# Where the mLSTM score weights come from: a second broadcast matrix, or the one already built for the row maximum

## The chip, the cores and the metric

The kernel is one program on all 8 cores of a Trainium2 chip, written in Bass and timed as the device time, in microseconds, of the slowest core. Each core has one batch row of the prompt (2,048 tokens) and 16 of the 128 decode sequences (8 tokens each, 128 tokens in all). The weights are the same on every core, and the cores do not exchange data.

## The reference

One layer of a hybrid trunk. A token row is normalised and projected by one matrix (1024 x 3080) into u, v, q, k, v', o and eight gate values. Half of the mixer is a gated MLP over chunks of 128 tokens, the other half an mLSTM with four heads of 128. The part that matters here is the mLSTM's chunk:

```python
b = jnp.cumsum(lf, axis=-1)
g = b + m[..., None]
D = b[..., :, None] - b[..., None, :] + ig[..., None, :]
D = jnp.where(tril, D, -jnp.inf)
m_t = jnp.maximum(g, jnp.max(D, axis=-1))
w_intra = jnp.exp(D - m_t[..., None])
s = jnp.einsum('bhtd,bhsd->bhts', q, k) * w_intra
num = jnp.einsum('bhts,bhse->bhte', s, v) + w_inter[..., None] * jnp.einsum('bhtd,bhde->bhte', q, C)
```

`lf` is the log of a sigmoid of the forget gate, `m` the running maximum that the chunk before has left, `C` and `n` the state that it hands on. The mixer's two halves are joined, projected (1024 x 1024) and added to the residual. A squared-ReLU MLP with 4,096 hidden columns, a gated per-layer embedding and a final norm follow.

## The kernel before, in words

**Tiles and phases.** A core has 17 tiles of 128 tokens: 16 of the prompt and one, the sample tile, with the decode sequences. They run in two supergroups of 9 and 8 tiles; the sample tile is the fifth of the first. Each supergroup goes through phase A (the mixer), phase B (the MLP, with its weights in quarters) and phase C (embedding gate and final norm).

**The pipeline of phase A.** Five stages work on five tiles at a time: N (norm and transposes), P (the projections), P1 (the gated MLP and the mLSTM's gates), M1 (the mLSTM itself) and M2 (its norm and the output projection, called out-projection below). In iteration `it` of a supergroup, N works on tile `it`, P on `it-1`, P1 on `it-2`, M1 on `it-3`, M2 on `it-4`. So the first supergroup has five full iterations (4 to 8), in the last two of which the sample tile is in M1 and M2; the second has four (4 to 7). Behind them come one iteration without N, one without P and one with M1 and M2 alone.

**What sets the order.** A planner (`run_streams`, line 82) merges the stages' operations of an iteration into one fixed program for each engine. It takes next whichever stage's operation could start first by its own estimate of costs; a TensorE operation that would have to wait is put back by `PE_WAIT_MARGIN` (line 39, 3.5 us). Once the order is fixed, an engine runs its instructions in that order, and an instruction that waits holds everything behind it on its engine. Semaphores connect the engines.

**PSUM banks.** P uses banks 1 to 3, P1 bank 4 alone, M1 banks 5 and 6, M2 bank 7, N bank 0. P1 goes through its one bank step after step: transposes of q and k (copied out as QT by ScalarE and KT by VectorE), the position-mixing matmuls (WM), the transposes of their product YGM, the cumulative sum of the forget gates (a matmul with CM, 128x4), and the broadcast described next.

**The two broadcasts.** P1 ends with `aa`, the input gate less the cumulative gate, one value for each token and head. `bcast_rows` spreads it along rows: two small VectorE operations split it into two bf16 parts, POOL multiplies them onto an identity (DGA, 128x1024), and two matmuls with a matrix of ones give a 128x512 bank. VectorE adds the causal mask (PBIG, [t, s]) and takes the row maximum (`redmax`), from which the running maximum `mt` follows. M1 later does the same with `cc` = cumulative gate less `mt` (DGC, into BIG1, [s, t]), ScalarE takes exp of it with `aa` as bias, TensorE makes the scores as K Q^T ([s, t]) and VectorE multiplies both into STB, which is the stationary operand of the matmul with v'.

I call the two matmuls of P1's broadcast of `aa` "broadcast A" and those of M1's broadcast of `cc` "broadcast C". From one broadcast A to the next is one turn of the pipeline, and "iteration" below means that stretch.

All operations go through helpers, so the profile shows their lines: L323 matmul, L330 transpose, L421 ScalarE, L425 tensor_tensor, L433 tensor_scalar, L440 scalar_tensor_tensor, L447 copy, L456 reduction, L462 memset. Tile names are AR for the work arena (nearly everything in SBUF), SMALL for the per-token vectors, pb for PSUM banks, CM for the constant matrices, IDB for the identity, ONESB for the ones, CST for the mLSTM's state.

## Time and profile before

| | |
|---|---|
| median of the runs shown | 1352.41 us (1337.08 and 1367.75) |
| time of the profiled execution | 1340.24 us |
| its span, on the slowest core (core 6) | 1338.7 us; other cores from 1316.7 us |
| busy: TensorE (PE) | 985.2 us, 74% |
| busy: VectorE (DVE) | 612.7 us, 46% |
| busy: ScalarE (ACT) | 439.4 us, 33% |
| busy: GpSimd (POOL) | 331.4 us, 25% |
| phase A, about | 99 to 345 us and 791 to 1000 us |

The phases follow from the order of the instructions on each engine. Before 99 us the first supergroup waits for its weights. Busy shares are averages over phases with different limits, so the stretch that a change touches has to be looked at by itself.

### The profile page before, as it was taken

To read this page: it belongs to the slowest core of one execution; us is meant where nothing else is said; L and a number is where in the kernel's file an instruction comes from. 1 tells how busy PE (TensorE), PEld (TensorE's weight loads), DVE (VectorE), ACT (ScalarE), POOL (GpSimd) and SP (SyncE) were. 2 spreads that over 40 slices of the span, in tenths; PEclk is the share of its full clock that TensorE was granted. 3 is DMA by queue.
4 is the path that set the end of the run, shared out by engine and by line. 5 is a ranking of instruction groups with operands and counts; after the bars stand their busy time and mean duration, and the time that the engine had idled before them with its cause. 6 is when DMAs were issued, how large, how long until landed. Compare 5 with 4: busy or idle time off the path is not lost.

```text
span 1338.7 us, 16796 instructions; the slowest of 8 cores (1316.7 to 1338.7 us)
## 1 busy us (share of the span) xinstructions
PE 985.2 (74%) x5157; PEld 474.3 (35%) x5252; DVE 612.7 (46%) x1461; ACT 439.4 (33%) x941; POOL 331.4 (25%) x512
## 2 busy tenths in 40 slices
PE   0267777765379978999886387788445998999875
PEld 0123434432134534444433143343212443444432
DVE  1026665555245643333456246665542433333355
ACT  1135543442351201111265254554324211111264
POOL 3124454343131210000233034444422000000032
PEclk9988988876589989999989698888666999999987
DMA  7970006035296762600199500000733972500012
GB/s 134 224 99 1 1 10 62 3 44 83 63 139 129 121 148 31 96 1 0 24 180 182 169 1 1 1 1 1 106 44 62 152 123 33 96 1 1 12 64 83
DMA packets 82762, 91.28 MB, mean 68 GB/s; under 512 B 14450, under 2 KB 64754, under 8 KB 82674
## 3 DMA queue, kind: packets, MB, share of 16 engines
q0 software_dynamic: 53760, 61.90, 31.1%
q1 hardware_dynamic: 28914, 28.29, 7.4%
q8 instruction: 44, 0.72, 0.2%
q14 instruction: 44, 0.36, 0.1%
HBM read 133.96 MB, written 13.93 MB: 110 GB/s over the span
## 4 chain that ended last, share of the span: by engine, by line
PE 54%; DVE 11%; DMA 10%; ACT 8%; POOL 8%; issue 8%; SPq 0%; DVEq 0%; ACTq 0%; POOLq 0%
PE pb L323 52%; ACT AR L421 7%; DMA AR<-w_in 4%; DVE AR L425 4%; POOL AR L425 3%; PE pb L330 3%; DVE AR L440 2%; POOL SMALL L425 2%; DMA AR<-sC 2%; DVE SMALL L425 2%; DMA o_Cs<-AR 1%; DMA AR<-pp 1%; POOL SMALL L433 1%; POOL AR L310 1%; DVE CST L440 1%
## 5 line engine op out<-in xcount | busy, mean ns | idle before, releaser
L323 PE MATMUL pb<-AR 128*128 128x512 bf16 (+3 forms) x4116 | 892.4, 371 | 100.0 <-DVE AR L425 58.5
L323 PEld LDWEIGHTS pb<-AR 128*128 128x128 bf16 x4196 | 394.0, 102 | 550.6 <-issue 196.5
L421 ACT ACTIVATE AR<-pb 128x512 f32<-128x512 f32 (+4 forms) x347 | 187.1, 553 | 519.1 <-PE pb L323 456.0
L425 DVE TENSOR_TENSOR H<-H,pb 128x512 f32<-128x512 f32 x170 | 116.7, 686 | 203.3 <-PE pb L323 194.6
L330 PE MATMUL pb<-IDB,AR 128*128 128x128 bf16 x722 | 83.9, 246 | 146.6 <-ACT AR L421 90.2
L425 DVE TENSOR_TENSOR AR<-AR 128x512 bf16<-128x512 f32 (+3 forms) x180 | 113.0, 632 | 159.0 <-ACT AR L421 158.4
L433 POOL TENSOR_SCALAR SMALL<-SMALL 128x1 f32<-128x1 f32 (+1 forms) x102 | 23.8, 233 | 411.1 <-ACT AR L421 344.6
L330 PEld LDWEIGHTS pb<-IDB,AR 128*128 128x128 bf16 x722 | 58.5, 112 | 184.4 <-issue 175.6
L421 ACT ACTIVATE AR<-H 128x1024 bf16<-128x1024 f32 x68 | 71.6, 1053 | 115.0 <-POOL SMALL L462 63.6
L425 DVE TENSOR_TENSOR AR<-pb,GN 128x1024 bf16<-128x1024 bf16 x51 | 62.2, 1219 | 82.5 <-PE pb L330 82.5
L425 POOL TENSOR_TENSOR AR<-IDB,SMALLB 128x1024 bf16<-128x1024 bf16 x34 | 68.5, 2014 | 86.1 <-DVE SMALL L447 41.8
L421 ACT ACTIVATE AR<-H,SMALL 128x1024 bf16<-128x1024 f32 x51 | 58.4, 1146 | 61.6 <-POOL SMALL L462 40.8
L425 POOL TENSOR_TENSOR SMALL<-SMALL,NEGH 128x1 f32<-128x1 f32 (+1 forms) x102 | 70.3, 689 | 15.5 <-POOL SMALL L433 0.6
L421 ACT ACT_TABLE_LOAD x33 | 42.3, 1283 | 52.8 <-DVE AR L425 33.5
L323 PE MATMUL pb<-AR,ONESB 128*128 128x512 bf16 x53 | 21.5, 468 | 50.4 <-POOL AR L425 23.2
L425 DVE TENSOR_TENSOR SMALL<-SMALL 128x4 f32<-128x4 f32 x204 | 39.8, 195 | 40.9 <-POOL SMALL L425 16.8
L425 POOL TENSOR_TENSOR AR<-AR,RV 128x512 f32<-128x512 f32 x34 | 46.9, 1378 | 16.4 <-DVE AR L433 13.6
L310 POOL DMA_DIRECT2D AR<-w_in x14 | 12.6, 906 | 143.1 <-PE pb L323 127.3
L440 DVE SCALAR_TENSOR_TENSOR AR<-AR,pb 128x512 f32<-128x512 f32 x34 | 22.8, 683 | 47.8 <-ACT AR L421 26.0
L310 POOL DMA_DIRECT2D AR<-w_up x16 | 14.6, 920 | 114.9 <-PE pb L323 114.9
L421 ACT ACTIVATE SMALL<-SMALL 128x4 f32<-128x4 f32 x102 | 18.7, 202 | 57.3 <-DVE SMALL L425 29.2
L421 ACT ACTIVATE AR<-AR 128x128 f32<-128x128 f32 x68 | 20.9, 307 | 45.9 <-POOL SMALL L462 27.0
(75 smaller groups left out, 532.8 us busy)
## 6 DMA issues: line engine op xcount, KB each, us to landing
AR<-w_up POOLq DMA_DIRECT2D x16, 1024.0 KB, 16.4
AR<-w_down POOLq DMA_DIRECT2D x16, 1024.0 KB, 25.1
AR<-w_in POOLq DMA_DIRECT2D x12, 1024.0 KB, 33.8
y_p<-AR SPq DMA_DIRECT2D x16, 512.0 KB, 3.3
H<-xp SPq DMA_DIRECT2D x9, 512.0 KB, 10.4
AR<-w_out POOLq DMA_DIRECT2D x2, 2048.0 KB, 56.7
AR<-sC SPq DMA_DIRECT2D x8, 512.0 KB, 4.4
AR<-w_pg POOLq DMA_DIRECT2D x2, 2048.0 KB, 16.8
```

The costliest lines, as they stand in the source:

```text
L310: lambda e, out=out, in_=in_, sem=sem, kw=kw: e.dma_start(out=out, in_=in_, **kw).then_inc(sem, 16))
L323: ins = e.matmul(out, l, r, start=(i == 0), stop=(i == n - 1))
L330: return self.op("pe", lambda e: e.transpose(out, in_, ident), [in_, ident], [out], cost=0.14)
L421: return S.op("act", lambda e: e.activation(out=out, in_=in_, func=func, **kw), aps(in_, bias, scale), aps(out, accum))
L425: return S.op(eng, lambda e: e.tensor_tensor(out=out, in0=in0, in1=in1, op=op), [in0, in1], [out])
L433: return S.op(eng, lambda e: e.tensor_scalar(out=out, in0=in0, scalar1=s1, scalar2=s2, op0=op0, **kw), aps(in0, s1, s2), aps(out, accum))
L440: return S.op(eng, lambda e: e.scalar_tensor_tensor(out=out, in0=in0, scalar=scalar, in1=in1, op0=op0, op1=op1, **kw), aps(in0, scalar, in ...
```

## The change

The matrix of P1, PBIG = broadcast of `aa` plus mask in [t, s] layout, is kept in two buffers until the tile is in M1. There its exp is taken with a bias for each row, `negq` = -(the larger of the row maximum and the running maximum before), which equals the weight exp(D - m_t). Broadcast C, DGC and the second mask addition are gone. The scores are made as Q K^T in [t, s] layout, multiplied into SUN (bf16), and turned by four TensorE transposes into a bank of M1, from which ScalarE copies STB. The planner's margin goes from 3.5 to 2.0.

```diff
-PE_WAIT_MARGIN = 3.5
+PE_WAIT_MARGIN = 2.0
...
-            PBIG = A.f32(512, ("p (h s) -> p h s", dict(h=4)))
+            PBIG2 = [A.f32(512, ("p (h s) -> p h s", dict(h=4))) for _ in range(2)]
...
-            DGC = A.bf(1024, ("p (h s) -> p h s", dict(h=8)))
+            SUN = A.bf(512, ("p (h s) -> p h s", dict(h=4)))
...
                 bcast_rows(g % 5, 0, aa, DGA, ps_A)
+                PBIG = PBIG2[d2]
                 tt("dve", PBIG, ps_A.rearrange("p (h s) -> p h s", h=4),
                    CM[:, CM_MASK + ty, :].unsqueeze(1).to_broadcast([128, 4, 128]), ALU.add)
-                redmax(mx, PBIG)
-                tt("dve", mx, mx, bb, ALU.add)
+                cm = sm(136, 4)
+                redmax(cm, PBIG)
+                tt("dve", mx, cm, bb, ALU.add)
...
-                bC = bM1.next()
-                ps_C = PB[bC][:, :]
-                bcast_rows(g % 5, 8, cc, DGC, ps_C)
-                tt("dve", BIG1, ps_C.rearrange("p (h s) -> p h s", h=4),
-                   CM[:, CM_MASKT + ty, :].unsqueeze(1).to_broadcast([128, 4, 128]), ALU.add)
-                yield
+                cm = sm(136, 4); negq = sm(148, 4)
+                tt("dve", negq, cm, mprev, ALU.max)
+                ts("dve", negq, negq, -1.0, ALU.mult)
                 for h in range(4):
-                    act(BIG1[:, h, :], BIG1[:, h, :], AF.Exp, bias=aa[:, h:h + 1])
+                    act(BIG1[:, h, :], PBIG2[d2][:, h, :], AF.Exp, bias=negq[:, h:h + 1])
                 bsc = bM1.next()
-                ps_sc = PB[bsc][:, :].rearrange("p (h t) -> p h t", h=4)
+                ps_sc = PB[bsc][:, :].rearrange("p (h s) -> p h s", h=4)
                 for h in range(4):
-                    S.mm(ps_sc[:, h, :], [(KT[d2][:, h, :], QT[d2][:, h, :])])
-                tt("dve", STB, ps_sc, BIG1, ALU.mult)
+                    S.mm(ps_sc[:, h, :], [(QT[d2][:, h, :], KT[d2][:, h, :])])
+                tt("dve", SUN, ps_sc, BIG1, ALU.mult)
+                yield
+                btr = bM1.next()
+                for h in range(4):
+                    S.tr(PBB[btr][:, h * 128:(h + 1) * 128], SUN[:, h, :], IDB[:])
+                cp("act", STB, PBB[btr][:, 0:512].rearrange("p (h t) -> p h t", h=4))
```

The planner's order changes with it in every iteration of phase A. Phase B keeps its order, phase C nearly so, and the order of SyncE's transfers is the same. Three places, all in iteration 7 of the second supergroup; the number after pb is the PSUM bank.

TensorE, from the projection of v (bank 2) to the position-mixing matmuls. Before:

```order
L323 MATMUL pb2<-AR 128x512 x8
L330 MATMUL pb7<-IDB,AR 128x128 x4
L323 MATMUL pb3<-AR 128x512 x8
L323 MATMUL pb7<-AR 128x512 x8
L323 MATMUL pb6<-AR,ONESB 128x512 x2
L323 MATMUL pb1<-AR 128x512 x8
L323 MATMUL pb7<-AR 128x512 x8
L323 MATMUL pb5<-AR 128x128 x4
L323 MATMUL pb4<-AR,WM 128x128 x4
```

and with the change:

```order
L323 MATMUL pb2<-AR 128x512 x8
L323 MATMUL pb3<-AR 128x512 x8
L330 MATMUL pb7<-IDB,AR 128x128 x4
L323 MATMUL pb6<-AR 128x128 x4
L330 MATMUL pb0<-IDB,AR 128x128 x8
L323 MATMUL pb7<-AR 128x512 x8
L330 MATMUL pb5<-IDB,AR 128x128 x4
L323 MATMUL pb1<-AR 128x512 x8
L323 MATMUL pb7<-AR 128x512 x8
L323 MATMUL pb6<-AR 128x129
L323 MATMUL pb5<-AR 128x129
L323 MATMUL pb6<-AR 128x129
L323 MATMUL pb5<-AR 128x129
L323 MATMUL pb4<-AR,WM 128x128 x4
```

The scores (four 128x128, bank 5 before, 6 now) have moved from behind the out-projection (bank 7, its two halves of eight) to ahead of it; the transposes of SUN (bank 5) stand between its halves, and the matmuls with v' (128x129) ahead of WM.

ScalarE, from the copy of QT (bank 4) to that of q (bank 1, its second use). Before:

```order
L421 ACTIVATE AR<-pb4 128x512
L421 ACTIVATE AR<-pb1 128x512
L421 ACTIVATE AR<-pb2 128x512
L421 ACTIVATE AR<-pb7 128x512
L421 ACTIVATE AR<-pb3 128x512
L421 ACTIVATE AR<-AR,SMALL 128x128 x4
L421 ACTIVATE AR<-pb1 128x512
```

and with the change:

```order
L421 ACTIVATE AR<-pb4 128x512
L421 ACTIVATE SMALL<-SMALL 128x4 x2
L421 ACTIVATE AR<-AR,SMALL 128x128 x4
L421 ACTIVATE AR<-pb1 128x512
L421 ACTIVATE AR<-pb2 128x512
L421 ACTIVATE AR<-pb3 128x512
L421 ACTIVATE AR<-pb7 128x512
L421 ACTIVATE AR<-pb5 128x512
L421 ACTIVATE AR<-pb1 128x512
```

The four exps of the score weights (AR,SMALL) now stand ahead of the three activations of the projections (banks 1, 2, 3: gelu of u and v, tanh of o), and the copy of YT (bank 7), which the out-projection reads, behind all of them.

VectorE, from M1's numerator copies (128x2x129) to the split of `aa`. Before:

```order
L425 TENSOR_TENSOR SMALL<-SMALL,RV 128x4 x2
L447 COPY AR<-pb 128x2x129 x2
L447 CAST AR<-pb 128x4x128
L433 TENSOR_SCALAR SMALL<-pb 128x4
L425 TENSOR_TENSOR SMALL<-SMALL 128x4
L447 CAST SMALLB<-SMALL 128x4
L425 TENSOR_TENSOR SMALLB<-SMALL,SMALLB 128x4
L447 COPY SMALL<-pb 128x8
L425 TENSOR_TENSOR AR<-AR 128x516
L440 SCALAR_TENSOR_TENSOR CST<-CST,SMALL,pb 128x129 x4
```

and with the change:

```order
L447 COPY AR<-pb 128x2x129 x2
L440 SCALAR_TENSOR_TENSOR AR<-pb,GN,AR 128x128 x4
L425 TENSOR_TENSOR AR<-AR 128x516
L440 SCALAR_TENSOR_TENSOR CST<-CST,SMALL,pb 128x129 x4
L425 TENSOR_TENSOR SMALL<-SMALL,RV 128x4 x2
L447 CAST AR<-pb 128x4x128
L447 COPY MRUN<-SMALL 128x4
L447 COPY SMALL<-pb 128x8
L433 TENSOR_SCALAR SMALL<-pb 128x4
L425 TENSOR_TENSOR SMALL<-SMALL 128x4
L447 CAST SMALLB<-SMALL 128x4
L425 TENSOR_TENSOR SMALLB<-SMALL,SMALLB 128x4
```

The two operations that prepare P1's gates (SMALL,RV) stood first; now they stand behind M1's state update (CST), and so does the gates' cumulative sum, which needs them.

## Rows read from the trace of the kernel before

**Rows 1.** The page: granted TensorE clock, 40 slices of the span, tenths.

```profile
PEclk9988988876589989999989698888666999999987
```

**Rows 2.** Windows: us, busy of PE, PEld, DVE, ACT, POOL, PEclk, DMA share, GB/s.

```profile
121.80:199.30 77.50, 61.62 (x367) 31.48 (x373) 51.39 (x171) 41.54 (x105) 35.72 (x45) 0.92 0.02 5
199.30:345.00 145.70, 94.43 (x519) 47.70 (x526) 78.86 (x281) 54.18 (x157) 59.57 (x73) 0.77 0.36 48
813.60:915.60 102.00, 85.37 (x488) 42.83 (x496) 65.95 (x227) 55.78 (x140) 47.72 (x59) 0.88 0.00 1
915.60:1000.00 84.40, 45.45 (x217) 21.16 (x221) 44.87 (x160) 26.46 (x87) 31.43 (x39) 0.68 0.40 57
891.10:915.60 24.50, 20.62 (x122) 10.23 (x124) 16.17 (x58) 13.79 (x35) 12.01 (x16) 0.92 0.00 1
```

**Rows 3.** TensorE's timeline, iteration 7: start, us, instruction xcount, [idle before <-releaser].

```profile
891.49 0.63 PE L323 MATMUL pb<-AR,ONESB 128*128 128x512 bf16 x1 [2.74 <-DVE AR L425]
...
895.69 0.55 PE L330 MATMUL pb<-IDB,AR 128*128 128x128 bf16 x7
...
899.02 3.62 PE L323 MATMUL pb<-AR 128*128 128x512 bf16 x16
902.47 0.59 PE L323 MATMUL pb<-AR,ONESB 128*128 128x512 bf16 x2
...
906.85 0.38 PE L323 MATMUL pb<-AR,WM 128*128 128x128 bf16 x4
...
911.42 0.33 PE L323 MATMUL pb<-SMALL,CM 128*128 128x4 f32 x2
...
916.04 0.63 PE L323 MATMUL pb<-AR,ONESB 128*128 128x512 bf16 x1 [2.73 <-DVE AR L425]
...
923.51 6.18 PE L323 MATMUL pb<-AR 128*128 128x512 bf16 x16
```

**Rows 4.** TensorE's timeline, iteration 4 of the second supergroup.

```profile
831.00 0.38 PE L323 MATMUL pb<-AR,WM 128*128 128x128 bf16 x4 [2.15 <-POOL AR L447]
831.22 3.85 PE L323 MATMUL pb<-AR 128*128 128x512 bf16 x19
```

**Rows 5.** ScalarE's timeline, iteration 7 of the second supergroup.

```profile
896.55 0.58 ACT L421 ACTIVATE AR<-pb 128x512 bf16<-128x512 bf16 x1
897.15 1.28 ACT L421 ACT_TABLE_LOAD   x1
898.44 1.57 ACT L421 ACTIVATE AR<-pb 128x512 bf16<-128x512 f32 x3
...
905.99 1.28 ACT L421 ACTIVATE AR<-AR,SMALL 128x128 f32<-128x128 f32 x4
...
909.55 0.52 ACT L421 ACTIVATE SMALL<-SMALL 128x4 f32<-128x4 f32 x2
```

**Rows 6.** POOL's timeline, ahead of and in iteration 7 of the second supergroup.

```profile
888.62 2.35 POOL L425 TENSOR_TENSOR AR<-IDB,SMALLB 128x1024 bf16<-128x1024 bf16 x1 [2.25 <-DVE SMALL L447]
...
899.31 1.89 POOL L425 TENSOR_TENSOR AR<-IDB,SMALLB 128x1024 bf16<-128x1024 bf16 x1 [2.00 <-DVE SMALLB L425]
901.29 0.19 POOL L433 TENSOR_SCALAR SMALL<-SMALL 128x1 f32<-128x1 f32 x1
```

**Rows 7.** VectorE's timeline, iteration 7 of the second supergroup.

```profile
909.69 0.23 DVE L425 TENSOR_TENSOR SMALL<-SMALL,RV 128x4 f32<-128x4 f32 x2
...
913.68 1.12 DVE L440 SCALAR_TENSOR_TENSOR CST<-CST,SMALL,pb 128x129 f32<-128x129 f32 x4
```

**Rows 8.** Groups of instructions: xcount | busy, mean ns of one | idle before, releasers.

```profile
L425 POOL TENSOR_TENSOR AR<-IDB,SMALLB 128x1024 bf16<-128x1024 bf16 x34 | 68.5, 2014 | 86.1 <-DVE SMALL L447 41.8 <-DVE SMALLB L425 35.8 <-DVE SMALL L453 8.5
L425 DVE TENSOR_TENSOR AR<-pb,CM 128x512 f32<-128x512 f32 x34 | 23.4, 687 | 21.0 <-PE pb L323 20.8
```

**Rows 9.** The page's costliest groups, columns as in rows 8: the TensorE transposes.

```profile
L330 PE MATMUL pb<-IDB,AR 128*128 128x128 bf16 x722 | 83.9, 246 | 146.6 <-ACT AR L421 90.2
```

More of the change, by code:

```diff
@@ L832, in stage_M1 @@
                 yield
-                bC = bM1.next()
-                ps_C = PB[bC][:, :]
-                bcast_rows(g % 5, 8, cc, DGC, ps_C)
-                tt("dve", BIG1, ps_C.rearrange("p (h s) -> p h s", h=4),
-                   CM[:, CM_MASKT + ty, :].unsqueeze(1).to_broadcast([128, 4, 128]), ALU.add)
+                cm = sm(136, 4); negq = sm(148, 4)
[3 more added lines that the diff above has]
+                    act(BIG1[:, h, :], PBIG2[d2][:, h, :], AF.Exp, bias=negq[:, h:h + 1])
+                bsc = bM1.next()
+                ps_sc = PB[bsc][:, :].rearrange("p (h s) -> p h s", h=4)
+                for h in range(4):
+                    S.mm(ps_sc[:, h, :], [(QT[d2][:, h, :], KT[d2][:, h, :])])
+                tt("dve", SUN, ps_sc, BIG1, ALU.mult)
                 yield
+                btr = bM1.next()
                 for h in range(4):
-                    act(BIG1[:, h, :], BIG1[:, h, :], AF.Exp, bias=aa[:, h:h + 1])
-                bsc = bM1.next()
-                ps_sc = PB[bsc][:, :].rearrange("p (h t) -> p h t", h=4)
-                for h in range(4):
-                    S.mm(ps_sc[:, h, :], [(KT[d2][:, h, :], QT[d2][:, h, :])])
-                tt("dve", STB, ps_sc, BIG1, ALU.mult)
+                    S.tr(PBB[btr][:, h * 128:(h + 1) * 128], SUN[:, h, :], IDB[:])
+                cp("act", STB, PBB[btr][:, 0:512].rearrange("p (h t) -> p h t", h=4))
                 yield
```

## The prediction

> **What bounds the kernel now.** The page's busy shares come first: TensorE works 74% of the span and no other engine half of it, and the clock row shows where TensorE does not get its full rate [rows 1]. That average hides phase A, which alone is changed, so I read windows of phase A next [rows 2]. The full iterations, those in which all five stages have a tile, fill 77.5 us of the first supergroup (three iterations) and 102.0 us of the second (four): seven of them, 179.5 us, 25.6 us each. The two iterations in which the sample tile is in M1 and M2, and the ends of the pipelines, are in the 145.7 and the 84.4 us windows. The last window is a single full iteration, 24.5 us, with TensorE 20.6, VectorE 16.2, ScalarE 13.8 and POOL 12.0 us busy: no engine is full, so the turn is held by a chain.
>
> TensorE's timeline of that iteration shows the chain [rows 3]. Broadcast A stands at 891.49 and again at 916.04, each with 2.7 us of idle in front, and the position-mixing matmuls at 906.85 and the cumulative sum at 911.42 lie between. P1 has one PSUM bank, so these steps of one tile cannot overlap those of the next, and the turn is the sum of three legs. One matmul of each broadcast pair lacks its record; POOL's product before the first ends at 888.62 + 2.35 = 890.97 [rows 6], so I count from 891.1. The legs are 15.75 us to the mixing matmuls, 4.57 to the cumulative sum, and 4.2 to the next broadcast. Between the first two, TensorE is the busy engine; the third is a latency through VectorE and POOL. Broadcast C, which the change removes, is in the first leg: its two matmuls at 902.47 follow 3.62 us of matmuls without an idle gap. TensorE never waited for it here.
>
> **The change part by part.** Removed, for each of 17 tiles, is half of what the grouped rows count for 34 [rows 8]: one POOL product of 2.0 us, one mask addition of 0.69 on VectorE, and two matmuls of 0.59 together [rows 3]. Added are four transposes, one ScalarE copy of a 128x512 bank at about 0.58 [rows 5], and two 128x4 VectorE operations, which replace the two of the split. The scores, their product and the exps keep their sizes.
>
> The transposes: seven of them took 0.55 us in a run of their own [rows 3], so four are about 0.3. Their mean duration is 246 ns each [rows 9], which is a pipeline's length and would give 1.0 if they did not overlap. I take 0.3, because the row in rows 3 is this very shape back to back. The Trainium skill (TensorE: Matmul & The Clock Gate, section "Part 4: PE-mode transpose") gives about 275 ns for one inside a kernel, close to the 246 of the trace as a duration; priced by it, the four would be an estimated 1.1 us, 0.8 more in each tile, and the sum below would be some 13 us higher.
>
> If only this direct work counted, TensorE would gain 0.3 us a tile and nothing else would be on the path. But the orders in the section on the change move more than that, and I walk the new order with the rows' durations, leg by leg.
>
> Leg one. Before, ScalarE ended the QT copy at 897.13, 6.0 us after the broadcast, loaded a table (1.28) and ran the three operations of 1.57 whose last is the YT copy: 900.0, or 8.9 after the broadcast [rows 5]. TensorE needs YT for the out-projection, after the projections, and its 16 matmuls at 899.02 (eight of the o-projection, eight of the out-projection) run through without a gap [rows 3]: it did not wait. With the change, QT and the two small exps end at about 6.3. The four score exps (1.28 [rows 5]) now follow at once, to 7.6; then the table load, to 8.9; gelu, gelu and tanh (1.57), to 10.4; and only then YT, to 11.0. TensorE's work ahead of the out-projection is the o-projection, which now starts straight behind v's, and short transposes and scores; it arrives at about 9.5. So it waits 1.5 us for ScalarE, a wait that is new. From 11.0 on come half the out-projection (1.73, eight of the row's 16 at 3.46), four transposes (0.3), the q-projection and the other half (3.46) and four small matmuls (0.45): the mixing matmuls start at 16.9 instead of 15.75, **+1.1 us**. What they wait for on POOL's side comes earlier, not later: POOL's product for broadcast C ended at 901.20 and the gated MLP's rstd waited behind it until 901.29 [rows 6]; that relief, up to 0.9, is not on the path.
>
> Leg two. Before, the gates' two additions ran on VectorE at 909.69 for 0.23, ahead of the state update of 1.12 at 913.68 [rows 7], and their two ScalarE steps (0.52 [rows 5]) were done before TensorE came to the cumulative sum. With the change they stand behind the state update, which needs M1's last matmuls. From 16.9: four mixing matmuls 0.25, 16 projection matmuls (3.46) with the four of the old state between them (0.3), then the four of the new state 0.6, the state update 1.12, the additions 0.23 and ScalarE 0.5. That makes 6.45 instead of 4.57, **+1.9 us**.
>
> Leg three. Before, 4.2 us: VectorE's copy of v' between, four small operations, and POOL's product at 2.35 [rows 6]. With the change nothing of M1 is in between, and I take POOL's product at 1.89, the shorter of the two durations that it shows there [rows 6], since VectorE's wide operations of M1 are now done before it starts. That gives 3.4, **-0.8 us**.
>
> Sum for a full iteration: 24.5 + 1.1 + 1.9 - 0.8 = 26.7. Seven such are 186.9 against 179.5, so +7.4. What is queued behind the new waits: on TensorE the q-projection, and behind the cumulative sum the transposes that serve N; both belong to stages with slack in the turn. Before the pipeline is full, I count nothing. In the sample's two iterations M1 and M2 wait for loads of the state, so nothing there either. In the last three iterations of each supergroup there are fewer projections, gelus and norms, so the YT copy is early again and the shorter M1 shows: M1 loses 2.0 + 0.69 + 0.59 and gains 0.3 + 0.58 in latency, at most 2.4 each; since M2's chain runs beside it I take 0.7, 0.4 and 0.8, twice, which is -3.8. Phases B and C: zero, their orders stand. Together +3.6, on the profiled execution's 1340.24: **1344 us**. That execution lies 12 us under the median of the two runs shown, which are 2.3% apart; the forecast is for a run like the profiled one. A change under 2%, 27 us, would not be told from none.
>
> **The rivals.** Slower, through the clock. In iteration 7's sequel TensorE idles twice for a wait and the 16 matmuls behind it take 6.18 us at 923.51 instead of 3.62 at 899.02 [rows 3]: 2.6 us more in one group, 0.39 us a matmul against 0.23, so for most of the group the clock was at its lower level, 1.2 GHz. Windows with more idle show less clock: 0.92 at 79% TensorE busy, 0.77 at 65% and 0.68 at 54% [rows 2]. The change puts a 1.5 us wait into the middle of an iteration and lengthens another. If that pulls down one group of 16 in each of the some 13 iterations that have projections or out-projections beside M1, it adds 34: **1378**. It decides from about nine iterations on (3.6 + 9 x 2.6 = 27). Against it: a wait of 2.15 us on TensorE was followed by 19 matmuls in 3.85 us, at full rate [rows 4]. Chance 0.22.
>
> Faster. The planner's walk may be pessimistic where mine is: if ScalarE's four exps fill time in which it waited anyway and the gates' additions run earlier than M1's update in time, waits vanish and POOL's and VectorE's relief shows. Then an iteration goes down towards TensorE's own work: 24.5 less 3.3 of idle is 21.2, less 0.3 of direct work, plus 1.3 of latency that no order hides, 22.2. That is 2.4 in each of 13 iterations: -31, **1309**. For it speaks that broadcast C was the longest chain in M1; against it, that TensorE never stood waiting for it in rows 3. Chance 0.24.
>
> Transposes at their full duration: 4 x 0.246 instead of 0.3 on M1's path is 0.7 a tile, +12: **1356**. The back-to-back row speaks against it, so its chance is 0.03. (The Trainium skill's page TensorE: Matmul & The Clock Gate, "Part 4: PE-mode transpose", is the rule for it.)
>
> The change does nothing: broadcast C was hidden, and the waits that I walk in are absorbed by the 2.7 us in front of broadcast A, so that the turn stays 24.5: **1340**, chance 0.05.
>
> **How the numbers follow.** My forecast has 0.46, with a range of its own from 1330 to 1358 (legs one and two are uncertain by about a microsecond each, over seven to thirteen iterations). The range for 8 in 10 reaches to both outer rivals, 1308 to 1378. Faster by over 2% takes the faster rival and leaves a little for it short of the bound: 0.23. Slower by over 2% is the clock: 0.22. Within: 0.55.
>
> **What would show it.** In the changed kernel's trace: the out-projection's first half waits about 1.5 us, released by ScalarE; the cumulative sum comes 6.4 us after the mixing matmuls and waits for ScalarE's gates; broadcast A follows it after 3.4 us; a full iteration takes 26.7; POOL's product on the identity is there 17 times and lasts 1.9. If the iteration is under 24, legs one and two failed; if it is over 28 at a granted clock under 0.8, the clock rival holds.

## The result, and the profile after

The changed kernel takes 1364.3 us (median of 11 runs) against 1336.97 us (median of 10): **2.1% slower**, ratio 1.0212 with a 95% interval from 1.0189 to 1.0235, which has 2% inside it. The medians are of all runs, while the ratios leave out those in which the cores of one die show a lower granted clock and take longer (1407.6 us in one run of the change). The forecast was 1344 us, within 2%; the time lies inside the range of 1308 to 1378 us, on the side of the slower rival, but not for its reason.

The page of the changed kernel, busy times and granted clock:

```profile
PE 983.9 (72%) x5286; PEld 474.0 (35%) x5286; DVE 599.9 (44%) x1444; ACT 450.3 (33%) x958; POOL 296.3 (22%) x495
PEclk9987888786679989999998698888766999999988
```

and two of its groups, which answer to [rows 8, 9]:

```profile
L330 PE MATMUL pb<-IDB,AR 128*128 128x128 bf16 x790 | 90.0, 244 | 145.2 <-ACT AR L421 92.8
...
L425 POOL TENSOR_TENSOR AR<-IDB,SMALLB 128x1024 bf16<-128x1024 bf16 x17 | 32.6, 1920 | 49.2 <-DVE SMALLB L425 33.3
```

The change does what it says: 17 products fewer on POOL, 68 transposes more on TensorE, and less busy time on TensorE, VectorE and POOL altogether (a little more on ScalarE). The time is longer because the engines wait more: in the seven full iterations, as a mean over the cores, TensorE was busy for 147.2 us and idle for 31.6 before, and is busy for 143.5 and idle for 47.6 now. Windows of the same stretches as [rows 2] (its slowest core is core 1):

```profile
129.10:211.20 82.10, 61.95 (x378) 31.95 (x378) 48.80 (x168) 43.85 (x108) 29.18 (x42) 0.87 0.02 4
211.20:360.60 149.40, 92.25 (x538) 47.55 (x538) 74.68 (x275) 58.77 (x164) 49.40 (x67) 0.77 0.36 47
829.10:938.20 109.10, 82.36 (x504) 42.33 (x504) 65.14 (x224) 58.46 (x144) 38.87 (x57) 0.88 0.00 1
938.20:1022.60 84.40, 44.44 (x231) 21.73 (x232) 40.12 (x155) 27.98 (x90) 25.23 (x35) 0.70 0.44 61
911.00:938.20 27.20, 20.57 (x126) 10.55 (x126) 16.27 (x56) 14.61 (x36) 9.70 (x14) 0.88 0.00 1
```

The full iteration in the last of these windows takes 27.2 us, with TensorE as busy as before (20.57 us, 20.62 before). All seven are alike now, 27.2 to 27.5 us as means over the cores; before they ran from 23.9 to 28.1. Its timeline on TensorE answers to [rows 3]:

```profile
911.10 1.01 PE L323 MATMUL pb<-AR,ONESB 128*128 128x512 bf16 x2 [3.26 <-POOL SMALL L462]
911.91 3.62 PE L323 MATMUL pb<-AR 128*128 128x512 bf16 x8
...
916.18 3.62 PE L323 MATMUL pb<-AR 128*128 128x512 bf16 x16
...
919.98 0.38 PE L323 MATMUL pb<-AR 128*128 128x128 bf16 x4
...
922.02 1.89 PE L323 MATMUL pb<-AR 128*128 128x512 bf16 x8 [1.21 <-ACT AR L421]
923.74 0.39 PE L330 MATMUL pb<-IDB,AR 128*128 128x128 bf16 x4
...
928.15 0.38 PE L323 MATMUL pb<-AR,WM 128*128 128x128 bf16 x4
...
934.71 0.35 PE L323 MATMUL pb<-SMALL,CM 128*128 128x4 f32 x2 [1.85 <-ACT SMALL L421]
...
938.33 1.01 PE L323 MATMUL pb<-AR,ONESB 128*128 128x512 bf16 x2 [3.26 <-POOL SMALL L462]
```

Legs of 17.05, 6.56 and 3.62 us, where 16.9, 6.45 and 3.4 were forecast (15.75, 4.57 and 4.2 before). The out-projection at 922.02 waits 1.21 us for ScalarE, the cumulative sum at 934.71 waits 1.85 us for the gates. On ScalarE, the exps (917.22), the table load, and the four activations whose last is the YT copy stand as the order had them, to 921.9; the gates' two steps run at 934.06:

```profile
917.22 1.28 ACT L421 ACTIVATE AR<-AR,SMALL 128x128 f32<-128x128 f32 x4
918.51 1.28 ACT L421 ACT_TABLE_LOAD   x1
919.81 2.06 ACT L421 ACTIVATE AR<-pb 128x512 bf16<-128x512 f32 x4
...
934.06 0.50 ACT L421 ACTIVATE SMALL<-SMALL 128x4 f32<-128x4 f32 x2 [0.69 <-DVE SMALL L425]
```

The other iterations come from POOL's products for broadcast A: from the end of one to the end of the next is an iteration. The table has sums of the means over the eight cores of each profiled run. "First" are the two first iterations with M1, "full" the seven, "sample" the two with the sample tile in M1 and M2, "last" the four without N or without P.

| kernel | first | full | sample | last | time against before |
|---|---|---|---|---|---|
| before | 44.7 | 178.9 | 62.7 | 109.4 | |
| the change | 53.7 | 191.1 | 66.6 | 109.9 | 1.0212 (1.0189 to 1.0235) |
| margin 3.5 | 53.5 | 191.0 | 66.6 | 109.6 | |
| before, margin 2.0 | 44.6 | 179.2 | 62.8 | 109.8 | 0.9992 (0.9974 to 1.0011) |
| gates first | 52.0 | 187.3 | 66.2 | 110.8 | 1.0159 (1.013 to 1.0187) |
| exps behind YT | 60.1 | 201.1 | 67.0 | 115.3 | 1.0355 (1.0314 to 1.0395) |
| gates and state update | 49.8 | 186.1 | 66.7 | 107.9 | 1.0129 (1.0091 to 1.0167) |
| both, and exps behind YT | 56.7 | 195.3 | 68.1 | 113.8 | 1.0324 (1.0289 to 1.036) |
| no transposes | 53.4 | 190.7 | 67.1 | 110.2 | 1.0262 (1.0223 to 1.0301) |
| YT first | 53.3 | 190.7 | 67.0 | 110.0 | 1.0166 (1.0135 to 1.0197) |
| first iteration | 50.6 | 191.6 | 66.3 | 110.6 | 1.0181 (1.0148 to 1.0214) |
| state load first | 53.4 | 191.2 | 61.4 | 109.9 | 1.0172 (1.014 to 1.0204) |
| five moves | 49.2 | 185.5 | 62.6 | 108.8 | 1.0086 (1.0055 to 1.0117) |
| scores held | 44.6 | 174.7 | 65.0 | 112.6 | 1.0097 (1.0059 to 1.0135) |
| held, and first iteration | 45.0 | 173.9 | 65.3 | 112.5 | 1.0083 (1.0054 to 1.0111) |
| held where full | 44.7 | 175.0 | 60.9 | 110.4 | 1.002 (1.0003 to 1.0038) |
| held, first supergroup's end too | 44.5 | 175.2 | 61.1 | 113.1 | 1.0021 (1.0005 to 1.0036) |
| held up to iteration 6 | 44.6 | 174.2 | 60.9 | 104.3 | 0.9956 (0.994 to 0.9973) |
| held up to iteration 5 | 44.7 | 176.3 | 61.0 | 103.5 | 0.9959 (0.9942 to 0.9976) |

So the change lost 12.2 us in the full iterations (7.4 forecast), 9.0 in the two first (none forecast), 3.9 with the sample tile (none) and 0.5 in the four last. The forecast gain of 3.8 was for six iterations, the third of each supergroup behind its last broadcast A; from there to the end of phase A the change gained 2.2 us (76.0 before, 73.7 after, both supergroups together). The means of the cores' whole spans differ by 26.9 us (1329.9 and 1356.8). The remaining 3.5 us lie outside phase A: 6.2 more behind its end in the second supergroup, and 2.7 less elsewhere. Where those 6.2 come from no run settles: the kernel before with margin 2.0 has nearly all of them too (332.2 us there, against 332.3 with the change and 326.0 before) at an unchanged time, so they do not need the new data path, and kernels with one and the same order there differ by 3.1 (331.6 with the state's load first, 334.7 without transposes).

What happens in the first iterations, on TensorE, VectorE and POOL, in the second supergroup. Before, where broadcast A stands at 791.52:

```profile
799.78 0.55 DVE L433 TENSOR_SCALAR AR<-AR,SMALL 128x512 f32<-128x512 f32 x1 [1.16 <-POOL SMALL L425]
804.75 0.39 PE L323 MATMUL pb<-AR,WM 128*128 128x128 bf16 x4
```

and with the change, where it stands at 802.64:

```profile
820.39 0.22 PE L323 MATMUL pb<-AR,WM 128*128 128x128 bf16 x1 [1.85 <-POOL AR L447]
```

```profile
812.65 0.69 DVE L440 SCALAR_TENSOR_TENSOR AR<-AR,MLGH 128x512 bf16<-128x512 f32 x1 [1.33 <-ACT AR L421]
813.26 0.54 DVE L433 TENSOR_SCALAR AR<-AR,SMALL 128x512 f32<-128x512 f32 x1
```

```profile
813.95 1.27 POOL L425 TENSOR_TENSOR AR<-AR,RV 128x512 f32<-128x512 f32 x1 [1.59 <-DVE SMALL L425]
...
816.95 1.05 POOL L425 TENSOR_TENSOR AR<-AR,SMALL 128x516 bf16<-128x516 bf16 x1 [1.74 <-ACT SMALL L421]
817.96 1.27 POOL L425 TENSOR_TENSOR AR<-AR,RV 128x512 f32<-128x512 f32 x1
```

The mixing matmuls wait for POOL's layer norm and come 17.7 us after the broadcast instead of 13.2; from there to the next broadcast both kernels take 8.8, so all of the loss is ahead of them. VectorE's gate of o (MLGH) waits for the tanh, which the exps and the load have delayed, and the layer norm's subtraction (813.26) is queued behind it; on POOL the weighting of v' stands in the middle of the layer norm and waits for an exp behind the second table load.

With the sample tile it is a transfer, on POOL and TensorE. Before:

```profile
226.96 1.90 POOL L425 TENSOR_TENSOR AR<-IDB,SMALLB 128x1024 bf16<-128x1024 bf16 x1 [1.82 <-DVE SMALL L447]
228.80 1.25 POOL L310 DMA_DIRECT2D AR<-sC  x1
```

```profile
235.54 1.71 PE L323 MATMUL pb<-AR 128*128 128x129 bf16 x16 [1.40 <-DMA AR<-sC]
```

and with the change:

```profile
239.00 1.89 POOL L425 TENSOR_TENSOR AR<-IDB,SMALLB 128x1024 bf16<-128x1024 bf16 x1 [7.39 <-DVE SMALLB L425]
240.84 1.25 POOL L310 DMA_DIRECT2D AR<-sC  x1
```

```profile
248.03 1.89 PE L323 MATMUL pb<-AR 128*128 128x129 bf16 x16 [6.40 <-DMA AR<-sC]
```

POOL waits 7.39 us for the split of aa instead of 1.82, the load of the last head's states is queued behind in both kernels, and TensorE then waits 6.40 us for it instead of 1.40.

### The profile page after: what moved, and what is told of

Same layout as the page of the kernel before. It is cut to its first block, busy times and chain, and to the rows that moved or that the text cites. A ratio compares the mean times of both kernels' runs of the same rounds, so it can differ in the third digit from the quotient of the medians.

```text
span 1361.4 us, 16868 instructions; the slowest of 8 cores (1353.2 to 1361.4 us)
## 1 busy us (share of the span) xinstructions
PE 983.9 (72%) x5286; PEld 474.0 (35%) x5286; DVE 599.9 (44%) x1444; ACT 450.3 (33%) x958; POOL 296.3 (22%) x495
## 4 chain that ended last, share of the span: by engine, by line
PE 56%; DVE 11%; ACT 9%; DMA 8%; POOL 7%; issue 7%; SPq 1%; DVEq 0%; ACTq 0%; POOLq 0%
PE pb L323 54%; ACT AR L421 8%; DMA AR<-w_in 4%; DVE AR L425 4%; POOL AR L425 3%; PE pb L330 3%; DVE AR L440 2%; POOL SMALL L425 2%; DMA AR<-sC 2%; DVE SMALL L425 1%; DMA o_Cs<-AR 1%; POOL AR L310 1%; DVE CST L440 1%; DVE H L425 1%; ACT SMALL L421 1%
## 5 line engine op out<-in xcount | busy, mean ns | idle before, releaser
L323 PE MATMUL pb<-AR 128*128 128x512 bf16 (+2 forms) x4196 | 899.3, 370 | 116.3 <-DVE AR L425 60.9
L421 ACT ACTIVATE AR<-pb 128x512 f32<-128x512 f32 (+4 forms) x364 | 196.4, 557 | 584.1 <-PE pb L323 465.1
L330 PE MATMUL pb<-IDB,AR 128*128 128x128 bf16 x790 | 90.0, 244 | 145.2 <-ACT AR L421 92.8
L330 PEld LDWEIGHTS pb<-IDB,AR 128*128 128x128 bf16 x790 | 65.7, 111 | 190.8 <-issue 174.1
L433 POOL TENSOR_SCALAR SMALL<-SMALL 128x1 f32<-128x1 f32 (+1 forms) x102 | 25.4, 249 | 468.9 <-ACT AR L421 346.9
L323 PE MATMUL pb<-AR,ONESB 128*128 128x512 bf16 x34 | 16.4, 581 | 52.7 <-POOL SMALL L462 39.0
L425 POOL TENSOR_TENSOR AR<-IDB,SMALLB 128x1024 bf16<-128x1024 bf16 x17 | 32.6, 1920 | 49.2 <-DVE SMALLB L425 33.3
L323 PE MATMUL pb<-SMALL,CM 128*128 128x4 f32 (+1 forms) x68 | 13.9, 276 | 35.5 <-ACT SMALL L421 23.8
## 6 DMA issues: line engine op xcount, KB each, us to landing
AR<-w_down POOLq DMA_DIRECT2D x16, 1024.0 KB, 24.2
```

What stands on the lines that cost most here:

```text
L323: ins = e.matmul(out, l, r, start=(i == 0), stop=(i == n - 1))
L330: return self.op("pe", lambda e: e.transpose(out, in_, ident), [in_, ident], [out], cost=0.14)
L421: return S.op("act", lambda e: e.activation(out=out, in_=in_, func=func, **kw), aps(in_, bias, scale), aps(out, accum))
L425: return S.op(eng, lambda e: e.tensor_tensor(out=out, in0=in0, in1=in1, op=op), [in0, in1], [out])
L433: return S.op(eng, lambda e: e.tensor_scalar(out=out, in0=in0, scalar1=s1, scalar2=s2, op0=op0, **kw), aps(in0, s1, s2), aps(out, accum))
```

## The experiments

**The margin.** One line each way.

```diff
-PE_WAIT_MARGIN = 2.0
+PE_WAIT_MARGIN = 3.5
```

> The changed kernel with the planner's margin back at 3.5; the data path stays the changed one. Theory (two new orders, ScalarE's exps ahead of the YT copy and the gates behind the state update, come from the new data path and not from the margin): both orders are still there in the full iterations, about 27.2 us each, 1358 to 1368 us, the same as the change. Rival (the margin made the bad order): a full iteration near 25 and a time of 1335 to 1345 us.

> The kernel before with the margin at 2.0 and nothing else. Theory (the margin alone does little): 1330 to 1345 us, within 0.5% of before. Rival (the margin is the cause): 1355 us or more, with full iterations of 27 us.

The changed kernel with margin 3.5 took 1360.93 us in its profiled run, with full iterations of 27.3; the kernel before with margin 2.0 is the same as before (0.9992). The margin is not the cause; it is the data path, and the runs below ask whether it acts through the order that it leads to.

From here on most runs keep the changed kernel's planned order on every engine and move only what is named: the planner's sequence is recorded, edited and issued.

**Gates first, then the state update too.**

```diff
+        log = _move(log, "gate", ("num",), False)      # both runs
...
+            # second run, from the state update (cst) on, behind the split of aa
+            k = max(j for j, x in enumerate(tags) if x == "split") + 1
+            si, sp = next((o[0], o[1]) for o in log if o[2] == "cst")
+            late = [o for o in log[:k] if o[0] == si and o[1] >= sp]
+            log = [o for o in log[:k] if o not in late] + late + log[k:]
```

> The changed kernel, its planned order kept on every engine but for one move: the gates' two additions on VectorE and their exp and ln on ScalarE are issued ahead of M1's numerator copies, as before the change. Theory (the cumulative sum waits for gates that stand behind the state update): the stretch from the mixing matmuls to the cumulative sum goes from 6.5 to about 4.7 us, a full iteration from 27.2 to 25.4, and with some of it in the other iterations too the time is 1343 to 1352 us. Rival (a chain of M1, or ScalarE, is next in line and as long): the cumulative sum or broadcast A then waits for something else, and the time stays at 1360 or more.

> The changed kernel, its planned order kept but for two moves: the gates ahead of M1's numerator copies, as in the run with the gates first, and M1's state update on VectorE (with the cast of the state on POOL) behind the split of aa, where it stood before. With the gates alone the mixing matmuls to the cumulative sum took 5.4 instead of 6.5 us, but the cumulative sum to broadcast A 4.2 instead of 3.6, since the state update and the copy of v' stood ahead of bb on VectorE. Theory (the whole chain from the gates to broadcast A was queued behind the state update): with both moves the second stretch is about 3.4 again with the first at 5.4, a full iteration 25.9 to 26.2, and the time 1349 to 1356 us. Rival (VectorE is simply full there, so the order doesn't matter): 1360 us, as with the gates alone.

Gates first: 1361.88 us, with full iterations of 26.8 instead of 27.3, so the rival. The cumulative sum moved up by 1.2 us and then waited for ScalarE's copy of the transposed YGM; the third leg grew from 3.6 to 4.2 us, since VectorE still ran the state update ahead of bb. On TensorE in that run:

```profile
925.69 0.38 PE L337 MATMUL pb<-AR,WM 128*128 128x128 bf16 x4
...
931.06 0.36 PE L337 MATMUL pb<-SMALL,CM 128*128 128x4 f32 x2 [0.66 <-ACT AR L441]
935.27 0.66 PE L337 MATMUL pb<-AR,ONESB 128*128 128x512 bf16 x2 [3.85 <-POOL SMALL L482]
```

With both moves 1353.31 us, as expected, with full iterations at 26.6 on the mean, a little over the 26.2 that the theory allowed. Legs two and three were queued behind the state update.

**Exps back behind YT.**

```diff
+            k = max(j for j, x in enumerate(tags) if x in ("tanh", "yt")) + 1
+            si, sp = next((o[0], o[1]) for o in log if o[2] == "sun")
+            late = [o for o in log[:k] if o[2] == "exp" or (o[0] == si and o[1] >= sp)]
+            log = [o for o in log[:k] if o not in late] + late + log[k:]
```

> The changed kernel, its planned order kept but for one move: on ScalarE the four score exps are issued behind the tanh and the YT copy, as before the change, and what in M1 needs them (the product SUN, its transposes and copy) behind them where it stood ahead. Theory (the exps ahead of the table load hold up YT and, where there is no out-projection yet, the tanh and behind it the gated MLP): the out-projection's wait of 1.2 us goes, a full iteration goes from 27.2 to about 26.0, the first iteration with M1 (26.9, 22.5 before) to about 23.5, together some 7 x 1.2 + 2 x 3.4 = 15 us: 1345 to 1353 us. Rival (the exps are then late for the scores, and their product, transposes and copy hold up the matmuls with v' and with them the mixing matmuls): no gain, 1360 or more. Rival (clock): the granted clock of full iterations rises as well, and the gain is larger than the wait removed.

1383.97 us: **my theory fell**, the first rival held. TensorE and ScalarE of that run:

```profile
940.38 1.89 PE L337 MATMUL pb<-AR 128*128 128x512 bf16 x8 [0.17 <-ACT AR L441]
943.77 0.38 PE L344 MATMUL pb<-IDB,AR 128*128 128x128 bf16 x4 [1.50 <-DVE AR L445]
...
947.00 2.12 PE L337 MATMUL pb<-AR 128*128 128x512 bf16 x12 [1.12 <-DVE SMALL L445]
```

```profile
940.25 1.28 ACT L441 ACT_TABLE_LOAD   x1
941.55 1.28 ACT L441 ACTIVATE AR<-AR,SMALL 128x128 f32<-128x128 f32 x4
```

The wait for YT went from 1.21 to 0.17 us, but the exps now stand behind the second table load, and the transposes of SUN, which stand between the halves of the out-projection on TensorE, wait 1.50 for the product, and the second half another 1.12. All three moves together, the two of the run before and this one, took 1379.29 us where I expected 1330 to 1342 on the theory that the gains add up: full iterations of 27.9, the exps' loss with part of the other gains.

**The added work by itself.**

```diff
-                    S.tr(PBB[btr][:, h * 128:(h + 1) * 128], SUN[:, h, :], IDB[:])
+                    S.op("pe", skip(lambda e, h=h: e.transpose(PBB[btr][:, h * 128:(h + 1) * 128], SUN[:, h, :], IDB[:])),
...
+                TAG[0] = "skip"
                 cp("act", STB, PBB[btr][:, 0:512].rearrange("p (h t) -> p h t", h=4))
...
-                    S.mm(hv(bx, by, h), [(STB[:, h, :], VAUG[d3][:, h, :])])
+                    S.mm(hv(bx, by, h), [((STB if Sched.PLAN is None else SUN)[:, h, :], VAUG[d3][:, h, :])])
```

What is marked "skip" has its place in the planned order but is not issued.

> The changed kernel in its own planned order on every engine, with the four transposes of SUN and the copy of STB left out, so that the matmuls with v' read SUN untransposed: the sums over s are left out of their right order. It prices what the change adds. Theory (the added work lies beside other waits and is not the loss): 0.3 us of TensorE and 0.6 of ScalarE an iteration, of which TensorE's part is on the path, and with it half a microsecond where TensorE waits for VectorE between the halves of the out-projection: 1354 to 1362 us. Rival (the added latency of product, transposes and copy, 2 to 3 us with the hand-overs, sits on M1's path and through it on the turn): full iterations near 25, 1345 us or less.

1371.15 us, not below the changed kernel: full iterations stay at 27.2 (190.7 for seven). Transposes and copy are no part of the loss of the full iterations where they stand. Of the 5.3 us by which the cores' spans are longer on the mean than the changed kernel's, 5.0 lie behind the last broadcast A, 2.6 of them in the rest of phase A; why they come, no run settles.

**Three moves by themselves, and five together.**

```diff
+        log = _move(log, "gelu_v", ("yt",), True)   # YT first
+        log = _move(log, "tanh", ("yt", "gelu_v"), True) if any(o[2] == "yt" for o in log) else log
...
+        log = _move(log, "sgm", ("vn",), True)   # first iteration
+        log = _move(log, "vw", ("ln",), True)
...
+        if len(d_) == 1 and s_ and d_[0][0] != s_[0][0]:
+            log = _move(log, "dma_pool", ("split",), False)   # state load first
```

> The changed kernel, its planned order kept but for one move on ScalarE in the seven full iterations: the copy of YT is issued ahead of v's gelu and the tanh. The score exps stay where the change has them, ahead of the table load. Theory, as the run with the exps moved back has left it (the out-projection waits for YT, but the exps are also needed early, since the transposes of SUN stand between the out-projection's halves): the out-projection's wait goes from 1.2 to about 0.2 us, the exps stay early, a full iteration goes from 27.2 to about 26.2, and the time from 1364 to about 1357 us. Rival (TensorE then waits for something else at the mixing matmuls, POOL's layer norm first of all): full iterations stay over 27, 1362 us or more.

> The changed kernel, its planned order kept but for two moves in the first iteration of each supergroup that has M1: on VectorE the gate of o (SGM, which needs the tanh) is issued behind the layer norm's subtraction instead of ahead of it, and on POOL the weighting of v' (VW, which needs an exp behind the second table load) behind the layer norm instead of in the middle of it. Theory (these two hold up the gated MLP, and so the mixing matmuls, which came at 17.6 us into that iteration instead of 12.7): that iteration goes from 26.9 to 22.5 to 24, the rest is untouched, and the time from 1364 to about 1357 us. Rival (what is next in line there, the state update ahead of the gates, takes up the gain): the iteration stays over 25.5 and the time over 1361.

> The changed kernel, its planned order kept but for one move on POOL in the iteration in which M1 has the sample tile: the load of the fourth head's states is issued ahead of the product for broadcast A. In the changed kernel POOL waited 7.4 us for that product's input with the load queued behind it, and TensorE then waited 6.4 us for the load. Theory (a transfer queued behind a waiting instruction): that wait goes to about 1 us, the iteration after it goes from 36.9 to 31 or 32 us, and the time from 1364 to about 1359 us. Rival (the transfer itself is slow when it is early, or the product comes late): the wait moves and the two iterations together keep their 66.7 us.

> The changed kernel with five moves: gates first, state update behind the split, YT first, the two of the first iteration, and the state's load first. Theory (nearly all of the loss is the issue order that the planner found, on four engines, and the removed broadcast C gives little by itself): a full iteration at 25.4, the first with M1 at 22, the sample's at 31: 1364 less 11, 7, 5 and 5 makes 1336 us, the same as before within 0.5%. If broadcast C's removal is a gain underneath, it is 1325 us or less. Rival (the gains overlap): 1345 us or more.

YT first: 1361.44 us and full iterations of 27.2, the rival by its iterations and half a microsecond under its time. TensorE and VectorE of that run:

```profile
923.64 1.67 PE L337 MATMUL pb<-AR 128*128 128x512 bf16 x7 [0.45 <-ACT AR L441]
...
928.57 2.12 PE L337 MATMUL pb<-AR 128*128 128x512 bf16 x12 [0.97 <-DVE SMALL L445]
```

```profile
925.26 1.44 DVE L460 SCALAR_TENSOR_TENSOR AR<-AR,MLGH 128x512 bf16<-128x512 f32 x1
926.62 1.21 DVE L445 TENSOR_TENSOR AR<-pb,GN 128x1024 bf16<-128x1024 bf16 x1
927.76 0.67 DVE L445 TENSOR_TENSOR H<-H,pb 128x512 f32<-128x512 f32 x1
```

The first half of the out-projection is a microsecond earlier, the second half is not: both use bank 7, and the residual addition that frees it (927.76) stands behind two long VectorE operations. (The row names the VectorE instruction that came last, a small one right behind that addition.) A wait taken away turned into another, in place.

First iteration: 25.2 and 25.4 instead of 26.9 and 26.8, 1362.45 us, a little more gain than the rival allowed and less than the theory. TensorE no longer waits for POOL's layer norm there, but 1.35 us (on core 0) for VectorE ahead of M1's matmuls with the old state. State load first: the sample's second iteration went from 36.9 to 31.5 us, as expected; the time, 1362.15 us on the slowest core, shows less of it than the 5 us that the iterations do; the mean of the cores' spans fell by 5.5. All five: 1352.01 us, the rival; the gains overlap and full iterations stop at 26.5.

**The score block held back.** One rule for the planner, which then finds the rest of the order itself.

```diff
+                if getattr(a, "tag", None) == "exp" and any(
+                        getattr(o[2], "tag", None) in ('op1', 'tanh') for s_, p_ in zip(streams, ptr) for o in s_[p_:]):
+                    continue
```

> The changed kernel with one rule added to the planner: the first score exp, and so everything behind it in M1, is not taken until the second half of the out-projection and the tanh of the iteration have been. The planner finds the rest by itself: the scores stand on TensorE behind the out-projection again, the transposes of SUN behind the mixing matmuls, and the gates and the split of aa on VectorE ahead of M1's numerator. Theory (the loss is that the planner, with broadcast C gone, starts the score block early, and that it then stands between the out-projection's halves on TensorE and ahead of the gates on VectorE): the mixing matmuls come after about 15.7 us, the cumulative sum after 4 more, broadcast A after 3.6 more, a full iteration at 23.5 to 25, and the time at 1335 to 1346 us. Rival (the chain product, transposes, copy is itself too long for an iteration, wherever it stands): full iterations at 26 or more and 1350 us or more.

Median 1357.35 us and ratio 1.0097, so the time missed. The theory's iterations came all but one: six full ones at 24.1 to 25.0 us and the last at 26.8, 174.7 for seven, **4.2 us less than before the change**, and 44.6 for the two first ones. What was lost went to the end of the second supergroup (32.4 and 30.3 us for its last two iterations, 28.5 and 26.3 before), to what follows its last broadcast A in phase A (46.1, 38.5 before) and to the sample tile (37.5, 33.4 before). With the two moves of the first iteration as well:

> As the run with the scores held, with the gate of o behind the layer norm's subtraction in the first iteration that has M1. Theory: that iteration loses a further 1 to 2 us in each supergroup, 2 to 4 us less in all, 1333 to 1344 us, so at or under the kernel before. Rival (that iteration ends on the state update there): no difference.

1350.61 us, the iterations as without it: the rival.

Then the rule was switched off where it lost, and the state's load issued first as above.

```diff
+                S.hold = m1 is not None and m1["ty"] == 0 and (it < n or n == 9)   # the other run: it < n alone
```

> As the run with the scores held, but the rule doesn't hold for the sample tile in M1 nor for the second supergroup's last iterations, and the load of the fourth head's states is issued ahead of the product for broadcast A. With the rule everywhere, full iterations came at 24.1 to 26.5 us (before 23.9 to 28), but the second supergroup's last two at 32.4 and 30.3 (before 28.4 and 26.3) and the sample's at 37.4 (before 33.4). Theory (the rule pays only where TensorE has the projections to do meanwhile): those come back to 28, 26.5 and 31.5, full iterations stay at 24 to 25.5, and the time is 1333 to 1342 us. Rival (what the rule gains in the full iterations is paid in what they leave to do at the end): the last iterations stay long, 1347 us or more.

> As the run before it, with the rule off in the last iterations of the first supergroup as well, and the gate of o behind the layer norm's subtraction where that matters. Theory: the first supergroup's last iterations were good with the rule (24.0 and 25.8, before 28.5 and 26.0), so switching it off there loses 3 to 5 us: 1336 to 1346 us. Rival (the order inside those iterations isn't the rule's doing): the same time as the run before it.

1340.21 us, ratio 1.002, as expected, though the second supergroup's iteration 8 did not come back to 28 us as the theory had it. With the rule off in the first supergroup's end too, and the two moves of the first iteration, 1338.42 us, ratio 1.0021: no different in time, so the rival, but iteration 9 of the first supergroup did lose the 3 us of the theory (27.2 us, 24.2 with the rule); they do not show in the time. In both, the second supergroup's iteration 8 took 34.0 us: as I read it, the held scores leave M1's numerator and state update for an iteration without projections to cover them. So the rule was taken off earlier there:

```diff
-                S.hold = m1 is not None and m1["ty"] == 0 and (it < n or n == 9)
+                S.hold = m1 is not None and m1["ty"] == 0 and (n == 9 or it < 7)   # the other run: it < 6
```

> As the run with the rule off in the second supergroup's last iterations, but the rule is off there from the last full iteration (7) on, and the gate of o behind the layer norm's subtraction where that matters. In that run iteration 7 took 27.0 and iteration 8 34.0 us, before 24.2 and 28.5, and TensorE, ScalarE and POOL waited there for M1's numerator, which the held scores had left for the iteration after. Theory (held scores leave M1's end to the next iteration, which has nothing to cover it with at the end of a supergroup): iterations 7 and 8 take 52 to 55 us together instead of 61, and the time is 1331 to 1337 us, a little under before. Rival (the unheld order in iteration 7 costs what the held one costs): 58 us or more together, 1338 us or more.

> As the run with the rule up to iteration 6 of the second supergroup, but only up to iteration 5. Theory: one more full iteration at 27 instead of 25 and the same end, 1 to 3 us slower than that run, 1333 to 1339 us. Rival (M1 needs two iterations to catch up): faster than that run.

1331.08 and 1331.34 us, ratios 0.9956 and 0.9959: **both a little faster than the kernel before** (by 0.2% to 0.6%, far less than 2%), with iterations 7 and 8 at 26.4 and 27.5 us in the first of them, within the 52 to 55 expected. The second gives away 2.1 us in the full iterations, as its theory had it, but is no slower in time, a miss by a microsecond or two. A full iteration of the first on TensorE:

```profile
856.34 3.62 PE L341 MATMUL pb<-AR 128*128 128x512 bf16 x16
...
860.87 7.29 PE L341 MATMUL pb<-AR 128*128 128x512 bf16 x35
868.00 0.39 PE L341 MATMUL pb<-AR,WM 128*128 128x128 bf16 x4
...
872.13 0.36 PE L341 MATMUL pb<-SMALL,CM 128*128 128x4 f32 x2 [0.56 <-ACT SMALL L448]
...
876.39 0.63 PE L341 MATMUL pb<-AR,ONESB 128*128 128x512 bf16 x1 [1.39 <-POOL AR L452]
```

From the out-projection through the scores to the mixing matmuls, 35 matmuls run without a wait; the gates are ready 0.56 us after TensorE asks; ahead of broadcast A it has M1's matmuls to do and idles 1.39 us instead of 3.26.

## Why the prediction was wrong

**The full iteration was right in its mechanism.** Both new waits were named with their engines, and the sum of 26.7 us measured 27.2 in the one shown and 27.3 as a mean of all. What it came short by in seven iterations is 7 x 0.6, and the kernel before was 0.6 us faster over all cores than on the one I read (178.9 against 179.5).

**The step that failed is "Before the pipeline is full, I count nothing."** The two first iterations with M1 lost 9.0 us, a third of the whole. I had walked the order change on ScalarE only where the out-projection waits for it. Where there is no out-projection yet, the same exps ahead of the same table load hold up the tanh, then VectorE's gate of o, and the layer norm behind it, into which POOL's weighting of v' comes on top. Taking just the gate and the weighting out of the layer norm's way gave back 3.1 of the 9.0 us, since another wait came up; holding the whole score block gave back all. The order of those iterations was there to be read as well.

**"In the sample's two iterations ... nothing there either" failed too**, by 3.9 us: a load queued on POOL behind a product that waits for VectorE. I had written that an instruction that waits holds everything behind it on its engine, but compared the order of SyncE's transfers alone, and this one is POOL's. Issuing it first gave back 5.2 us.

**Of the last iterations' gain of 3.8 us, 1.7 was there:** 0.5 lost in the table's four and 2.2 gained behind them. That a shorter M1 can show in the four is seen in the runs with the rule up to iteration 6 or 5, which have 104.3 and 103.5 us there against 109.4 before. What held them back in the change's own order no run shows.

**The clock rival did not happen.** Its price, 34 us, is near the loss of 27 by chance. The first half of the out-projection, right behind the 1.21 us wait, ran 8 matmuls in 1.89 us, as fast as the 16 at 899.02 in [rows 3]; TensorE's busy time in the first supergroup's full iterations is 61.95 us against 61.62 in [rows 2], though the mean granted clock there reads 0.87 instead of 0.92. The loss is idle time. The windows that spoke for it were picked, too: the 102.0 us window in [rows 2] has TensorE busy for 84% at a clock of 0.88, less than the 0.92 at 79%.

**Transposes at their full duration** did not happen either: the four at 923.74 took 0.39 us together, and leaving all of them out changed full iterations by 0.4 us in seven. Here the trace decides against pricing by the 275 ns that the Trainium skill (TensorE: Matmul & The Clock Gate, "Part 4: PE-mode transpose") gives for one in a kernel: the mean duration of 244 ns is near it, and they still cost the turn nothing that can be seen.

**The faster rival did not happen**, and its price did not come from rows: its 3.3 us of idle are 3.9 by the last window of [rows 2] (24.50 less 20.62), and its 1.3 us of latency stand in no row. No full iteration of the changed kernel, in any order and as a mean over the cores, is under 24.1 us, where it had 22.2. In the right order the changed kernel does have the full iterations 4.2 us shorter than before in sum, but the shortest before were as short (23.9 and 24.2); what was gained is mostly in iteration 4 of each supergroup, 24.1 and 24.4 us against 27.3 and 28.1. Whether the removal of broadcast C gave that, or the order alone, is not shown: the kernel before was not run with an order as carefully chosen.

**Why the order came out so.** The planner, with broadcast C's chain gone, sees the scores ready early and issues them early on every engine; they then stand ahead of the work that the turn waits for. That explanation rests on the run with the scores held, where the full iterations and the two first came back with transposes, copy and margin as in the change, and on the two after it. From the run with the rule limited on, about 4 us of the gain are in the sample column, where the state's load was issued first and the rule was off; which of the two gave them there was not separated.

## What to carry to other kernels

A change that shortens one stage's chain also makes its work ready earlier, and a greedy planner will issue it ahead of the work on the critical turn: walk the new order in every kind of iteration (first, full, special, last), on every queue, before believing the saved work. When a wait is moved away by a reorder, look at what shares its bank or its engine next; by the table's ratios, single moves here won back a seventh to a quarter of the loss each, and the one that moved the exps added to it; one rule for the planner won back half of it where it held everywhere, and nearly all once it was limited to where it paid, with the state's load moved as well. And a slowdown of a good idea may be its order: the same data path ran from 3.6% slower to 0.4% faster than the kernel before.

## What the runs showed that I had not expected

A 1.21 us wait of TensorE in the middle of an iteration left no slower matmuls behind it, while the group right behind the 3.26 us wait for broadcast A ran its 8 matmuls in 3.62 us instead of 1.89. The granted clock there is 0.50, which is the lower level, 1.2 GHz. Windows over that group, with the change and before:

```profile
911.90:915.30 3.40, 3.40 (x9) 1.18 (x8) 2.46 (x12) 2.17 (x7) 0.78 (x3) 0.50 0.00 0
891.90:895.00 3.10, 3.10 (x10) 1.12 (x8) 2.17 (x8) 2.53 (x11) 0.74 (x2) 0.57 0.00 0
```

Before the change the group was less often slow: over all cores and full iterations the wait was 2.8 us on the mean and the 8 matmuls took 3.14, with 9 groups of 56 at 1.89; with the change it is 3.3 and 3.60, and none is under 3.37. In the iteration shown this cost the turn little, since TensorE then waited for YT all the same.

Leaving out four transposes and a copy per tile, with the order kept, gave no gain at all: 1371.15 us.
